# Placing the gate quarters of the attention steps that turn a diagonal group

### Which function is being tuned?

```python
proj = x @ w_in                      # 40 column blocks of 128; the last 24 are gate logits
# stick-breaking attention, 4 heads of 64, strictly causal
z = q @ k.T * scale
strict = key_position < query_position
log_not = where(strict, -softplus(z), 0)
after = (sum of log_not over the keys behind this key, up to the query)
a = where(strict, exp(log_sigmoid(z) + after), 0)
y_b = a @ v
gates = sigmoid(gate_logits + b_gate)
merged = sum_i gates[i] * (branch[i] @ w_br[i])
h = LN(alpha * h + merged @ w_o)
# then a routed mixture of experts and a last LN
```

### What was edited?

Steps that turn a diagonal group (16 of 40) run each quarter one place earlier: two quarters stand ahead of value product 0, one ahead of product 1, one ahead of product 2. With four quarters in the step there is then none between product 2 and the next step's first scores; with five, the fifth stands there, and none is left for the end of the step. All other steps keep their order, and no instruction is added or removed.

```diff
                 for s in range(STEPS):
                     here = due(s + 1) - due(s)
-                    slot = lambda i: gates(due(s) + min(i, here))
                     turning = 1 <= s <= G
+                    ahead = 1 if turning and diagonal(s - 1) else 0
+                    slot = lambda i: gates(due(s) + min(i + ahead, here))
                     if turning:
                         for k in range(3):
                             turn(QT * (s - 1) + k)
```

### Where does the old version spend its time?

How to read it: one execution, slowest core, us unless ns; L and a number is a source line. 1 busy time by engine, 2 the same in 40 slices (tenths; PEclk the granted TensorE clock), 3 DMA queues, 4 the chain that set the end, 5 groups by cost and what they waited for, 6 DMA issues and landing times. The chain is left out here.

```text
span 1969.8 us, 25348 instructions
## 1 busy us (share of the span) xinstructions
PE 1838.2 (93%) x8798; PEld 1522.2 (77%) x8799; DVE 888.5 (45%) x1371; ACT 531.7 (27%) x785; POOL 430.4 (22%) x444
## 2 busy tenths in 40 slices
PE   3999999989999989999999996999999959999996
PEld 2788888877787768878888885787888857888885
DVE  6700000022332316666666654887554444444454
ACT  4422222232332314444444432002222201111110
POOL 5613233223333311020111100000332320111111
PEclk9999999999999999999999998999999979999999
DMA  6626656666665652332424117895655475627410
GB/s 234 224 103 207 228 198 209 212 206 204 248 236 201 230 168 76 112 111 91 130 72 129 38 36 241 227 255 180 214 191 204 155 310 227 266 108 300 149 51 33
DMA packets 120118, 345.33 MB, mean 175 GB/s; under 512 B 12257, under 2 KB 24673, under 8 KB 106721
## 3 DMA queue, kind: packets, MB, share of 16 engines
q1 hardware_dynamic: 102896, 262.40, 39.5%
q0 software_dynamic: 17136, 81.80, 11.9%
HBM read 206.79 MB, written 146.28 MB: 179 GB/s over the span
## 5 line engine op out<-in xcount | busy, mean ns | idle before, releaser
L61 DVE TENSOR_TENSOR w_lo<-w_raw,w_hi 128x1024 fp32r<-128x1024 f32 x39 | 61.8, 1585 | 424.7 <-ACT w_hi L55 395.2
L1188 DVE TENSOR_TENSOR_SCAN at_s<-at_s 128x512 f32<-128x512 f32 (+3 forms) x160 | 175.2, 1096 | 64.7 <-POOL at_s L1002 37.1
L69 PE MATMUL np_acc<-hT_hi,w_hi 128*128 128x512 f32 x480 | 188.8, 393 | 0.7 <-ACT np_out L315 0.7
L70 PE MATMUL np_acc<-hT_lo,w_hi 128*128 128x512 f32 x480 | 187.6, 391 | 0.0
L71 PE MATMUL np_acc<-hT_hi,w_lo 128*128 128x512 f32 x480 | 187.4, 390 | 0.0
L69 PE MATMUL gm_acc<-hT_hi,w_hi 128*128 128x512 f32 x384 | 154.2, 402 | 4.4 <-ACTq L697 4.4
L69 PE MATMUL at_acc<-hT_hi,w_hi 128*128 128x512 f32 x384 | 152.3, 397 | 6.0 <-PEq L574 6.0
L71 PE MATMUL at_acc<-hT_hi,w_lo 128*128 128x512 f32 x384 | 151.4, 394 | 0.0
L70 PE MATMUL at_acc<-hT_lo,w_hi 128*128 128x512 f32 x384 | 151.4, 394 | 0.0
L70 PE MATMUL gm_acc<-hT_lo,w_hi 128*128 128x512 f32 x384 | 151.4, 394 | 0.0
L71 PE MATMUL gm_acc<-hT_hi,w_lo 128*128 128x512 f32 x384 | 150.9, 393 | 0.0
(11 more groups left out here) (254 smaller groups left out, 3732.4 us busy)
## 6 DMA issues: line engine op xcount, KB each, us to landing
ex_split_scratch<-ps_pair POOLq DMA_DIRECT2D x32, 1024.0 KB, 5.3
gu_w<-ex_split_scratch SPq DMA_DIRECT2D x32, 1024.0 KB, 10.1
mb_gate<-projT_scratch SPq DMA_DIRECT2D x32, 768.0 KB, 8.0
w_raw<-w_in_in SPq DMA_DIRECT2D x39, 512.0 KB, 5.5
projT_scratch<-np_out SPq DMA_DIRECT2D x64, 256.0 KB, 3.0
ps_raw<-gu_w_in POOLq DMA_DIRECT2D x32, 512.0 KB, 6.3
dn_split_scratch<-mo_dn_pair SPq DMA_DIRECT2D x16, 1024.0 KB, 4.9
dn_w<-dn_split_scratch SPq DMA_DIRECT2D x4, 4096.0 KB, 15.0
```

Of the source, the lines that this page charges most:

```text
L61: nc.vector.tensor_tensor(w_lo[:, b], w_raw[:, b], f32(w_hi[:, b]), ALU.subtract).then_inc(w_split, 1)
L69: nc.tensor.matmul(out, w_hi[:, b, w], hT_hi[:, k, x], start=k == 0, stop=False)
L70: nc.tensor.matmul(out, w_hi[:, b, w], hT_lo[:, k, x], start=False, stop=False)
L1188: nc.vector.tensor_tensor_scan(x, x, x, start, ALU.mult, ALU.min).then_inc(scanned, 1)
```

### How long did it take before?

| | |
|---|---|
| median of three runs | 1972.75 us |
| the profiled execution's own time | 1971.33 us |
| its span in the profile | 1969.8 us |
| TensorE matmuls busy in the span | 1838.2 us, 93% |
| VectorE busy | 888.5 us, 45% |
| ScalarE busy | 531.7 us, 27% |
| attention stretch, 735 to 1185 us: TensorE busy | 436.56 of 450 us |
| the same stretch: VectorE, ScalarE busy | 276.32, 200.56 us |
| granted TensorE clock in that stretch | 1.00 of full speed |

### Did it help?

The kernel now needs 0.55% less time.

The changed kernel takes 1961.7 us (median of four runs, 1960.27 to 1964.22) against 1972.97 us of the kernel before in the same set (four runs, 1972.18 to 1975.85). The ratio is 0.9945, with a 95% interval of 0.9932 to 0.9959: about 11 us faster, inside the forecast range. Its profiled execution took 1961.23 us.

What follows compares the result with a forecast made beforehand. The prediction took TensorE to bound the attention stretch: nine waits costing about 14 us, less 2 us left over, made 12 us gained, less half a microsecond for steps with less slack, giving 1961.3 us, range 1958 to 1967 us.

Steps and rivals of the forecast that it cites:

- TensorE bounds the stretch and idles ahead of product 0: Attention stretch: TensorE busy 436.56 of 450 us; nearly all recorded idle is 12.0 us in 9 waits for VectorE's low part.
- the nine waits cost about 14 us: Ahead of value product 0 in nine diagonal-turning steps: waits cost more than their brackets, about 14 us against 12.0 recorded.
- about 2 us of it would be left, and 12 us gained before deductions: Ahead of product 0: a 1.38 us quarter covers six or seven waits almost wholly, leaving some 0.6 us of the longest two.
- the seven steps that turn a diagonal group without a wait gain nothing: The seven diagonal-turning steps with no wait ahead of product 0: the new order gains nothing there.
- the slack behind product 0 shrinks from 2.1 to 0.7 us and holds: Next step's turns start 5.6 us behind product 0 instead of 7.0; the last scan needed ends 4.9 us behind, slack staying positive.
- the step that the forecast read: The attention step with the 1.77 us wait, next turns at 891.49 us, from which the forecast took its slack.
- The feared new waits at the turns and at product 3: Strongest way to no gain: 16 steps each pay about 0.8 us, time near 1973 us; chance 0.07 of within 0.2%.
- the half microsecond that the forecast set aside for steps with less slack: Deduction of half a microsecond from the gain, for steps with less slack before the next step's turns.
- the stages behind only move forward: Stages after the attention: they start when it ends and should just move forward; no size given.
- TensorE's clock as constant: Attention stretch: the forecast read TensorE's granted clock as 1.00 and gave no term for a change.

### Why was the prediction right, and where a term was off?

The main cause of the measured gain is one quarter of the gate projection, six matmuls that take about 1.38 us together, that now runs while TensorE would wait for VectorE's low part ahead of value product 0. The recorded waits there fell from 12.0 us in nine steps to 2.3 us in four. Put there alone, with the later quarters left in place, the quarter made the kernel take 1961.11 us against 1974.68 us, the whole gain. With only the later quarters moved, and this one left where it was, the kernel took 1979.35 us, slower than before.

**That TensorE bounds the stretch and idles ahead of product 0.** Right. With the low parts moved ahead of VectorE's scan, and the quarters in their old places, the kernel took 1961.02 us: removing the lateness works as well as filling it. Doing both left no wait ahead of product 0 and took 1956.35 us against 1972.71 us; the 40 steps of the attention became 14.4 us shorter, far from the sum of the two gains, 22.0 us.

**That the nine waits cost about 14 us.** Right: measured from start to start product 0 came 13.4 us late in the nine steps, against 12.0 us in the brackets, 0.16 us more per wait, and the matmul behind it followed 0.30 us and not 0.23 us later, another 0.6 us in all.

**That about 2 us of it would be left, and 12 us gained before deductions.** This is the term that was mis-sized: 3.3 us were left and 10.1 recovered ahead of product 0. The prediction took it that the low part would come at the same time as before and the quarter would cover each wait up to its own length. In three steps that follow another diagonal step, the low part itself became later. The order there pushes value product 1, and through it ScalarE's high part 3, its gate sigmoid and SyncE's gate store, later against the end of the step; behind that gate store stands the store of the finished block of queries, and ScalarE's next copy into the same buffer waited for it (0.4 us in one wait before, 2.4 us in three after). With that store issued ahead of the gate stores, these waits were gone, only 1.1 us were left ahead of product 0, and the kernel took 1959.9 us. The prediction looked at VectorE's scans as what the shorter tail might uncover, and not at SyncE's queue.

**That the seven steps that turn a diagonal group without a wait gain nothing.** Right, and the cost was missed: with the new order in these seven alone the kernel took 1976.35 us against 1972.71 us, since three of them are the steps that delay the store.

**That the slack behind product 0 shrinks from 2.1 to 0.7 us and holds.** Right: in the step that the forecast read, the turns now start 5.6 us behind product 0 and the last scan ends 4.9 us behind it. The feared new waits at the turns and at product 3 do not appear in any step; TensorE's waits in the stretch are those ahead of product 0 and two ahead of scores. So the half microsecond that the forecast set aside for steps with less slack was not spent.

**That the stages behind only move forward.** Right within 0.9 us. That the total came out so near the forecast 1961.3 us is in part luck. In the 40 steps of the attention the gain was 10.7 us, and two things that the sum did not hold offset each other in the profiled execution: a start of the attention stage 2.5 us dearer, and earlier stages 2.6 us cheaper. By repeated runs the gain was 11 us against the 11.5 forecast.

### What carries over to other kernels?

When the engine that sets the time waits for another in the same place of a loop, independent work of the length of the wait placed right there recovers it. Move only that piece, since each piece moved elsewhere shifts what other engines release: here the one quarter moved in all 16 steps made the 40 steps 12.3 us shorter, and with the later quarters moved too it was 10.7 us. It is worth asking first why the other engine is late: here two lines of VectorE's order did as much as TensorE's new order.

Before filling a wait, follow everything that the delayed instruction releases to its end, the DMA queue and single buffers included. A store that waits in one queue behind an unrelated store can be the next limit.

### What did the runs show of the hardware?

The forecast took TensorE's clock as constant in this stretch. With recorded waits up to 1.77 us ahead of product 0 the clock stayed at 2.4 GHz. With longer ones it went either way. In the kernel with only the later quarters moved, it fell to 1.2 GHz behind the waits of 1.89 and 2.31 us in steps 12 and 22, at a cost of 1.55 and 1.59 us, and did not behind 1.89 us in step 32, where the granted clock was 1.00 over the next 3.4 us. In the one with the new order in the seven steps without a wait alone it held behind 1.85 and 2.30 us and fell behind 1.89 us, at a cost of 1.57 us. At the start of the stage it fell behind 2.02 us in the changed kernel and behind 1.86 us in the one with the first quarter alone moved (0.62 granted over the next 3.6 us), and held behind 1.79 us in the one with only VectorE's order changed. So a wait of about 2 us can cost nearly twice its length (1.89 and 1.55 us), and the same wait in another place costs only itself.

The Trainium skill, TensorE: Matmul & The Clock Gate, Part 1, describes a gate that halves the array's clock when it has idled and gives it the full clock under load, and says that the point at which the fast clock comes varies from run to run. The rows agree on the two levels: the same matmuls start 0.43 us apart behind the wait of 2.02 us and 0.23 us apart later. That the point varies between executions of one kernel no run here shows, as each kernel was traced once.
